# A hybrid decoder block on 8 cores: a separate buffer for the next tile's normalised input, and its v projection around the second norm's transposes

## The edit

The tile's transposed input u gets a buffer of its own, `Fu`. With it, four things move for every tile but the last:

- The next tile's first norm (`head_norm`) and the transposes `tru` move from the up projection to the end of the convolution branch: ACT computes the norm behind its evictions of `ctr`, TensorE transposes between `co` and `wo`, ACT and DVE evict into `Fu`. ACT then waits until all of `tru` are done before it squares the residual rows into `xn`.
- The next tile's v is projected in the tile before: its first half between `wo` and `tru2`, its second between `tru2` and `ua`. The first half's three evictions move from ACT to DVE, the second's stay on ACT, behind their evictions of `tru2`.
- The weight order follows: the v pieces stand between those of `wo` and `ua`. Tile 0 projects its v ahead of k.
- The evictions of `tru` no longer wait for POOL's halo copy; ACT's evictions of `ctr` wait for that of the tile before. ACT's early call of a logarithm (L1030) stays for the last tile alone.

The diff, cut to its core:

```diff
+        names = [nm for nm in full_names[1:] if nm not in v_names]
+        if ti + 1 == NFULL:
+            return names
+        at_v, at_alr = names.index(('ua', 0)), names.index(('dn', 1, 0))
+        return names[:at_v] + v_names + names[at_v:at_alr] + ['alr'] + names[at_alr:]
...
+        Fu = sb("Fu", [128, 8, TTM], BF16)
...
-            def v_proj(g, nb):
-                for gg in range(2):
-                    as_group(('v', g, gg), gg, [('v', gg, 0), ('v', gg, 1)], lambda kc, b: Fm[0][:, kc, :], nb, [4, 4])
+            def v_half(g, gg):
+                if gg == 0:
+                    for cp in range(4):
+                        wait_drained('tru', g, cp)
+                as_group(('v', g, gg), gg, [('v', gg, 0), ('v', gg, 1)], lambda kc, b: Fu[:, kc, :], NB, [4, 4])
...
-                v_proj(g, NB)
...
+                if ti + 1 < NFULL:
+                    head_transposes(ti + 1)
...
                 for gg in range(2):
                     as_group(('wo', g, gg), gg, [('wo', gg, 0), ('wo', gg, 1)], mg_src, NB, [4, 4])
-                transposes('tru2', g, NB, (xn_done, 2 * NB * ti + 2 * NB))
+                if ti + 1 < NFULL:
+                    v_half(g + 1, 0)
+                transposes('tru2', g, NB, (xn_done, 2 * NB * ti + (3 if ti + 1 < NFULL else 2) * NB))
+                if ti + 1 < NFULL:
+                    v_half(g + 1, 1)
...
-                if ti + 1 < NFULL:
-                    head_transposes(ti + 1)
...
+                if ti:
+                    act.wait_ge(u2_tail, ti)
...
-                act.activation(out=st_l[:, 15:16], in_=rmask[:, 1:2], func=AF.Ln)
+                if ti + 1 < NFULL:
+                    head_norm(ti + 1)
+                    evict_transposes('tru', g + 1, NB, R_G1, Fu)
+                    act.wait_ge(*full('tru', g + 1, 3))
+                else:
+                    act.activation(out=st_l[:, 15:16], in_=rmask[:, 1:2], func=AF.Ln)
...
                 evict_transposes('tru2', g, NB, R_G2, Fm[0])
                 if ti + 1 < NFULL:
-                    head_norm(ti + 1)
+                    v_evict(g + 1)
...
+                if more:
+                    evict_transposes('tru', g + 1, NB, R_G1, Fu)
...
                 dve.tensor_scalar(xn[:, 1, :], H[:, 1, :], st_r[:, 1:2], None, ALU.mult)._wait_ge(
-                    rstd_done, base + 1).then_inc(xn_done, 1)
+                    rstd_done, base + 1 + more).then_inc(xn_done, 1)
+                if more:
+                    v_evict(g + 1)
                 evict_transposes('tru2', g, NB, R_G2, Fm[0])
...
-                if ti + 1 < NFULL:
-                    dve.wait_ge(u2_tail, ti + 1)
-                    evict_transposes('tru', g + 1, NB, R_G1, Fm[0])
```

More of the change, by code:

```diff
@@ L154, in tile_names @@
     def tile_names(ti):
[L156 to L160, removed]
+        names = [nm for nm in full_names[1:] if nm not in v_names]
[3 more added lines that the diff above has]
+        return names[:at_v] + v_names + names[at_v:at_alr] + ['alr'] + names[at_alr:]
+    order = [pid[n] for n in v_names + ['alr'] + v_names] + [pid[n] for ti in range(NFULL) for n in tile_names(ti)]
+    first_use = [p not in order[:i] for i, p in enumerate(order)]
     with ExitStack() as stack:
@@ L431, in alpha_proj @@
                 for k in range(8):
-                    ins = pe.matmul(psb[u.b][0:16, 0:TT], wp[:, k, 0:16], Fm[0][:, k, 0:TT],
+                    ins = pe.matmul(psb[u.b][0:16, 0:TT], wp[:, k, 0:16], Fu[:, k, 0:TT],
                                     start=(k == 0), stop=(k == 7))
@@ L446, in k_proj @@
                         u = take('k', g, 2 * i + jc)
-                        ws_matmul(u, wp, jc, Fm[0], TT)
+                        ws_matmul(u, wp, jc, Fu, TT)
                     ws_piece_done(u)
-            def v_proj(g, nb):
-                for gg in range(2):
-                    as_group(('v', g, gg), gg, [('v', gg, 0), ('v', gg, 1)], lambda kc, b: Fm[0][:, kc, :], nb, [4, 4])
+            def v_half(g, gg):
[3 more added lines that the diff above has]
+                as_group(('v', g, gg), gg, [('v', gg, 0), ('v', gg, 1)], lambda kc, b: Fu[:, kc, :], NB, [4, 4])
             def kT_block(g, b):
@@ L596, in head_transposes @@
             def head_transposes(ti):
-                transposes('tru', ti, NB, (xn_done, 2 * NB * ti + NB))
+                transposes('tru', ti, NB, (xn_done, 2 * NB * ti + (0 if ti else NB)))
             for ti in range(NFULL):
@@ L606, in tensor_program @@
                     alpha_proj(0, TT)
+                    v_half(0, 0)
+                    v_half(0, 1)
                 k_proj(g, TT)
@@ L611, in tensor_program @@
                         u = take('q', g, 2 * i + jc)
-                        ws_matmul(u, wp, jc, Fm[0], TT)
+                        ws_matmul(u, wp, jc, Fu, TT)
                     ws_piece_done(u)
-                v_proj(g, NB)
                 def r_proj(gg):
-                    as_group(('r', g, gg), gg, [('r', gg, 0), ('r', gg, 1)], lambda kc, b: Fm[0][:, kc, :], NB, [4, 4])
+                    as_group(('r', g, gg), gg, [('r', gg, 0), ('r', gg, 1)], lambda kc, b: Fu[:, kc, :], NB, [4, 4])
                 def c_proj(nm, gg):
-                    as_group((nm, g, gg), gg, [(nm, gg, 0), (nm, gg, 1)], lambda kc, b: Fm[0][:, kc, :], NB, [4, 4])
+                    as_group((nm, g, gg), gg, [(nm, gg, 0), (nm, gg, 1)], lambda kc, b: Fu[:, kc, :], NB, [4, 4])
                 def gates(nm, pieces_of):
@@ L901, in ready @@
                     if b == 0 and ti:
-                        act.wait_ge(*full('tru2', g - 1, 3))
+                        act.wait_ge(*full('trog', g - 1, 3))
                     return (x_in[g % 2], 16) if g < 2 else (x_sw[g % 2], 16 * (g // 2))
@@ L926, in scalar_program @@
             head_norm(0)
-            evict_transposes('tru', 0, NB, R_G1, Fm[0])
+            evict_transposes('tru', 0, NB, R_G1, Fu)
             p_evict_transposes(NPT)
@@ L939, in scalar_program, with v_evict @@
                     alpha(0, TT, NB, True)
-                for gg in range(2):
+                def v_evict(g):
                     for b in range(NB):
-                        u = U['v', g, gg, b]
-                        act.activation(out=vt[:, b, gg * 512:(gg + 1) * 512], in_=psb[u.b][:, 0:512],
-                                       func=AF.Copy)._wait_ge(*full('v', g, gg, b)).then_inc(drained[u.b], 1)
+                        u = U['v', g, 1, b]
+                        act.activation(out=vt[:, b, 512:1024], in_=psb[u.b][:, 0:512],
+                                       func=AF.Copy)._wait_ge(*full('v', g, 1, b)).then_inc(drained[u.b], 1)
+                if ti == 0:
+                    v_evict(0)
                 def r_evict(gg):
@@ L1065, in scalar_program @@
                 if ti + 1 < NFULL:
-                    act.wait_ge(u2_tail, ti + 1)
-                if ti + 1 < NFULL:
-                    evict_transposes('tru', g + 1, NB, R_G1, Fm[0])
                     alpha(g + 1, TT, NB, True)
@@ L1210, in vector_program, with v_evict @@
                 base = NPT + 1 + ti * 3
+                more = 1 if ti + 1 < NFULL else 0
+                def v_evict(g):
+                    for b in range(NB):
+                        u = U['v', g, 0, b]
+                        dve.tensor_copy(vt[:, b, 0:512], psb[u.b][:, 0:512])._wait_ge(
+                            *full('v', g, 0, b)).then_inc(drained[u.b], 1)
                 if ti == 0:
                     scans(0, TT)
+                    v_evict(0)
                 k_evict(g, TT)
@@ L1346, in vector_program @@
                         scans(g + 1, TT)
-                last = ti + 1 == NFULL
                 if ti == 0:
@@ L1351, in vector_program @@
                     dve.scalar_tensor_tensor(H[:, b, :], H[:, b, :], st_r[:, b:b + 1], fgb[:, :], ALU.mult,
-                                             ALU.mult)._wait_ge(rstd_done, base + (2 if last else 3)).then_inc(y_ready, 1)
+                                             ALU.mult)._wait_ge(rstd_done, base + 2 + more).then_inc(y_ready, 1)
         def gpsimd_program(pool):
@@ L1402, in gpsimd_program @@
                 pool.tensor_scalar(xn[:, 2, :], hb[g % 2][:, 2, :], st_r[:, 2:3], 0.0, ALU.mult, ALU.add)._wait_ge(
-                    rstd_done, NPT + 1 + ti * 3 + 1).then_inc(xn_done, 1)
+                    rstd_done, NPT + 1 + ti * 3 + (2 if ti + 1 < NFULL else 1)).then_inc(xn_done, 1)
                 pool.tensor_copy(Fh[:, :, 0:2], Fh[:, :, TT:TT + 2])._wait_ge(
@@ L1422, in stream @@
                     n_ = pieces[p][1] * pieces[p][2]
-                    if i < 5 + NP:
+                    if first_use[i]:
                         sp.wait_ge(cast_done[cast_group[p]], cast_total[cast_group[p]])
```

## What the kernel has to compute

```python
u = rms_norm(h, norm_mix_g)
q, k, v, r, a_lr, c_in, g_gla, g_conf = split(u @ w_in)
log_a = log_sigmoid(a_lr @ w_alpha_up + b_alpha) / 16
o = rms_norm(gla_chunked(q * 128**-0.5, k, v, log_a), gla_norm_g) * silu(r)
c = c1 * sigmoid(c2)                       # c_in split in two
c = silu(layer_norm(causal_dwconv(c, 31 taps)))
merged = sigmoid(g_gla) * (o @ w_gla_o) + sigmoid(g_conf) * (c @ w_conf_o)
h = h + merged @ w_out
u = rms_norm(h, norm_ffn_g)
a, bv = split(u @ w_up)
h = h + (silu(causal_dwconv(a, 3 taps)) * bv) @ w_down
y = rms_norm(h, final_norm_g)
```

## Where the time went without the edit

| what | value |
|---|---|
| median of 3 runs | 2877.76 us (2875.52 to 2878.67) |
| the profiled execution's own time | 2878.38 us |
| its span on the slowest core (core 5), first to last instruction | 2876.8 us |
| spans of the other cores | 2865.8 to 2875.2 us |
| TensorE matmuls, share of the span busy | 89% |
| ScalarE, VectorE, GpSimd busy | 46%, 43%, 8% |
| mean granted TensorE clock, core 5 | 0.959 |

### One profiled run, no edit

How to read it: one execution, slowest core, us unless ns; L and a number is a source line. 1 busy time by engine, 2 the same in 40 slices (tenths; PEclk the granted TensorE clock), 3 DMA queues, 4 the chain that set the end, 5 groups by cost and what they waited for, 6 DMA issues and landing times.

```text
span 2876.8 us, 42628 instructions; the slowest of 8 cores (2865.8 to 2876.8 us)
## 1 busy us (share of the span) xinstructions
PE 2551.6 (89%) x14800; PEld 1398.7 (49%) x14800; DVE 1248.1 (43%) x2163; ACT 1319.4 (46%) x2623; POOL 239.3 (8%) x288
## 2 busy tenths in 40 slices
PE   3887705999999999999999899899999999999997
PEld 1443403555555555555555555555554555555553
DVE  3664401534534444444444354453453453444443
ACT  3764402545435435544544544455454454543542
POOL 2331012000100100100100100100100000010010
PEclk9998957999999999999999999999999999999999
DMA  8999999774564565556456457457556456456454
GB/s 172 160 184 149 205 106 160 211 226 152 174 211 163 177 199 178 176 184 211 159 184 227 141 193 228 149 167 237 162 172 224 155 176 225 154 171 211 147 174 150
DMA packets 195052, 518.15 MB, mean 180 GB/s; under 512 B 17697, under 2 KB 77163, under 8 KB 194852
## 3 DMA queue, kind: packets, MB, share of 16 engines
q1 hardware_dynamic: 125428, 445.45, 49.0%
q0 software_dynamic: 69424, 69.97, 15.8%
HBM read 536.56 MB, written 55.61 MB: 206 GB/s over the span
## 4 chain that ended last, share of the span: by engine, by line
PE 78%; issue 9%; ACT 6%; POOL 2%; DVE 2%; DMA 2%; SPq 0%; DVEq 0%; POOLq 0%; ACTq 0%
PE ps L381 41%; PE ps L401 29%; PE ps L423 2%; POOL wsc L1363 1%; ACT xn L981 1%; DVE xc L1273 1%; DMA px<-xp 1%; ACT pxn L851 1%; POOL xn L1402 1%; PE ps L553 1%; PE ps L674 1%; PE ps L675 1%; PE ps L432 0%; DMA wsl<-wsc 0%; DVE pcum L1142 0%
## 5 line engine op out<-in xcount | busy, mean ns | idle before, releaser
L381 PE MATMUL ps<-Fm,wsl 128*128 128x384 bf16 (+1 forms) x7392 | 1251.6, 330 | 15.2 <-DVE Fm L1104 9.3
L381 PEld LDWEIGHTS ps<-Fm,wsl 128*128 128x128 bf16 x7392 | 725.0, 98 | 528.3 <-issue 48.0
L401 PE MATMUL ps<-wsl,Fm 128*128 128x512 bf16 x2640 | 580.7, 379 | 2.1 <-POOL Fm L1400 1.7
L401 PEld LDWEIGHTS ps<-wsl,Fm 128*128 128x128 bf16 x2640 | 257.4, 98 | 302.2 <-issue 3.3
L1051 ACT ACTIVATE a_e<-ps,colv 128x384 f32<-128x384 f32 x242 | 160.9, 669 | 284.1 <-PE ps L381 283.4
L1320 DVE SCALAR_TENSOR_TENSOR a_e<-ps,colv,a_e 128x384 f32<-128x384 f32 x242 | 148.4, 613 | 251.0 <-ACT a_e L1051 250.9
L401 PE MATMUL ps<-wsl,sg 128*128 128x512 bf16 x1056 | 231.5, 379 | 1.6 <-issue 0.9
L423 PE MATMUL ps<-identb,xn 128*128 128x128 bf16 x792 | 65.3, 247 | 175.4 <-POOL xn L1394 110.0
L990 ACT ACTIVATE sg<-ps 128x384 bf16<-128x384 f32 x176 | 85.2, 491 | 283.8 <-PE ps L381 283.6
L401 PEld LDWEIGHTS ps<-wsl,sg 128*128 128x128 bf16 x1056 | 102.8, 98 | 123.7 <-issue 4.6
L1035 ACT ACTIVATE xn<-hb 128x512 bf16<-128x512 f32 x66 | 41.6, 630 | 245.4 <-DVE hb L1308 239.2
(11 more groups left out here) (159 smaller groups left out, 2597.1 us busy)
## 6 DMA issues: line engine op xcount, KB each, us to landing
wsl<-wsc SPq DMA_DIRECT2D x796, 512.0 KB, 3.6
y<-hb POOLq DMA_DIRECT2D x11, 1536.0 KB, 11.7
px<-xp SPq DMA_DIRECT2D x8, 2048.0 KB, 20.3
wsc<-w_in POOLq DMA_DIRECT2D x28, 512.0 KB, 49.1
hb<-xf POOLq DMA_DIRECT2D x9, 1536.0 KB, 11.2
wsc<-w_up POOLq DMA_DIRECT2D x22, 512.0 KB, 40.4
wsl<-wsc SPq DMA_DIRECT2D x22, 256.0 KB, 2.9
wsc<-w_down POOLq DMA_DIRECT2D x10, 512.0 KB, 62.6
```

The source lines that it names most:

```text
L381: ins = pe.matmul(psb[u.b][:, 0:TT], wp[:, k, jc * 128:(jc + 1) * 128], src[:, k, 0:TT], start=(k == 0), stop=(k == 7))
L401: ins = pe.matmul(psb[us[b].b][:, 0:512], src[:, b * 128:(b + 1) * 128], wp[:, kk, :], start=(kc == 0), stop=(last and kk == nk - 1))
```

## Expected

TensorE, holding 78% of the chain that ended last, was taken as the bound. -67.5 - 10.2 + 10.2 + 3 + 1.7 = -62.8 us from 2878.38 gave 2815.6, forecast as 2815 us (chance 0.81), range 2803 to 2842.

## Timing with the edit

Change in run time: -2.4%.

The changed kernel takes 2806.86 us (median of five runs) against 2875.52 us for the kernel before in the same comparison. The ratio is **0.9761**, 95% interval 0.9747 to 0.9775. The profiled execution took 2805.88 us; its slowest core, core 3, spans 2804.3.

A forecast was written before the change was run, and what follows sets the result against it.

The forecast's parts named there:

- What it removes: Between `wo` and `ua`: TensorE's waits, slow transposes and pipeline emptying go, 6.75 us a tile, 67.5 us over ten tiles.
- The 10.2 us of `ua` starts at the low clock: Up projection `ua`: 10.2 us lost over 11 tiles where it starts at low clock, counted as gained.
- The pause at the scores: Tile's start without v: TensorE waits for q's last eviction, 1.02 us a tile, 10.2 us lost in ten tiles.
- Tile 0's weight stream: Between `wo` and `ua` in tile 0, casts still landing: 3 us charged once for the weight queue.
- The spells of low clock: Convolution stage: tiles with low clock assumed to go from six to seven of ten, 1.7 us lost.
- The two clock terms: Low-clock starts of `ua`, 10.2 us gained, and low clock in the convolution stage, 1.7 us lost, added in the sum.
- ACT's early norm: `head_norm` behind the evictions of `ctr`: next rows normed near 1620.1, 8.6 us of slack before `tru`.
- the weight stream: Rival, `wo` to `ua`: weights become the bound and waits return, 52 us if all, 2841 if half; chance 0.08.
- the low clock at the scores: Rival: the new pause lets the clock fall through both halves of r, 104 us more, 2919; chance 0.04.
- the late norm: Rival of no change, before `tru`: ACT's next norm comes 15 us late and the gain goes, about 2877; chance 0.03.
- Transposes that hold the clock down: Rival: `tru2` stays at 2.72 us by itself, 1.22 x 10 of the gain is lost, 2827; chance 0.04.

The follow-up runs named there:

- e5: Changed kernel with only the first half of v moved back to the tile's start, between q and the scores; ratio 0.9978 to the kernel before.
- e1: Changed kernel with all of v back at the tile's start; `Fu`, early norm and early `tru` stay; 2868.67 us, ratio 0.9988 to the kernel before.
- e2: Changed kernel with only the second half of v moved back to the tile's start; 2803.17 us, ratio 0.9758 to the kernel before.
- e3: Changed kernel with four weight slots in place of five; 2807.40 us, ratio 0.9783 to the kernel before.
- e9: e6 with one of four gate pieces `gc` moved ahead of the transposes `trog`; 2751.68 us, ratio 0.9556 to the kernel before.
- e6: Changed kernel with r's first half ahead of the scores and ACT's first convolution reciprocal root earlier; 2771.09 us, ratio 0.9663 to the kernel before.
- e4: Changed kernel with r's first half ahead of the scores, attention output one group later; 2800.60 us, ratio 0.9736 to the kernel before.

## Looking back

### Why the prediction came out as it did

The way and the range were right: 2815 forecast, 2807 measured. The four signs that it named came: one wait left for the norm rows, `tru2` at 1.50 us in ten tiles, DVE's wait for the scores at 0.6 us or less, and a wait for q's evictions of 0.8 us, in 11 tiles rather than ten, since tile 0's v moved too. By its own steps:

- **What it removes**, 6.75 us a tile: right. `wo` to `ua` shows no wait and no slow transposes, and the first half of v covers the rows with 1.1 us to spare (1.0 forecast). e5 shows that this half carries it, e1 that the buffer by itself does not. The claim that the second half covers 1.03 us was too small: e2 measured 1.38 at full clock.
- **The 10.2 us of `ua` starts at the low clock**: gained in tiles 1 to 9. The last tile, which the change leaves with its wait, lost 2.3 us to one after the change (61.74 of wait for its last `ua`, 59.47 before).
- **The pause at the scores**, 1.02 us a tile: in the right place, a little small. It is 1.17: the scores start 0.86 us late, less than forecast, and 0.31 more goes between scores and transposes of k, which I had not priced. In a tile without spells, removal less pause were to give 5.73 us; tile 5 gives 225.23 - 1.65 - 217.80 = 5.78. The two errors are small and the net is right.
- **Tile 0's weight stream**, 3 us: its wait between norm rows and last `ua` is 66.26 against 63.09 in later tiles, 3.2 longer. TensorE's timeline around that stretch lists waits for weights of 0.48, 0.69 and 0.85 us, 2.0 of the 3.2; that weights cause the rest is not shown.
- **The spells of low clock**, the term that was mis-sized: seven tiles of ten assumed, 1.7 us lost; four came, 3.3 us gained, 5.0 in all. Its reason, that the slowest core has the most spells, did not hold: before the change core 7 has ten and core 5, the slowest, six.
- **The two clock terms were summed as if each stood alone**, and they do not. Tile 7 of the kernel before, which has no spell, by TensorE, POOL and the table of stretches:

```profile
2092.24 1.68 PE L423 MATMUL ps<-identb,xn 128*128 128x128 bf16 x24 [4.18 <-POOL xn L1402]
...
2153.08 0.20 POOL L1404 COPY Fm<-Fm 128x16 bf16<-128x16 bf16 x1 [61.10 <-PE ps L381]
```

```profile
2094.50:2100.00 5.50, 4.84 (x16) 2.30 (x17) 0.20 (x1) 5.40 (x11) 0.00 (x0) 0.50 0.00 0
```

Its transposes are nearly at full speed, its `ua` starts at 0.50, and its wait for the last `ua` is 1.63 us longer than that of tile 5, which has a spell. Of tiles 1 to 9 on all eight cores, 72 in all, 48 have a spell and no longer wait, 20 a wait longer by over 1.5 us and no spell, 4 both, and none neither: before the change every tile lost clock in one place or the other. After it no tile of the 72 has a longer wait, and 31 have a spell. On the profiled cores the two terms cost 20.1 us before (6 x 1.65 + 10.2) and 8.9 after (4 x 1.65 + 2.3). That is 11.2 gained, where the sum had 8.5. Why fewer tiles have a spell once the pause is gone is not shown.
- **What is left of the difference** comes from the start: against a forecast of 62.8 us the two profiled executions differ by 72.5, and POOL ends the casts at 450.2 us after the change and 454.4 before. Spells and casts are 9.2 of the 9.7 us between; the smaller terms above and some 3 us ahead of tile 0's `ua`, which I could not split, cancel nearly. The 4.2 us of the casts are luck as far as the runs show: the cores of one execution differ by more (442.2 to 454.4 before, 434.5 to 450.2 after). By the medians the two kernels differ by 68.7 us, 5.9 more than forecast.
- **ACT's early norm** ends at 1580.27, 7.5 us ahead of `tru`, where I counted 8.6: a table load of 1.28 us that I had left out. Nothing waited for it.

Of the rivals, the weight stream is refuted by e3, the low clock at the scores by the clock of 1.00 there, the late norm by its 7.5 us. Transposes that hold the clock down are refuted by `tru2`, where 24 of them run at 1.00 in 1.50 us. The Trainium skill ("TensorE: Matmul & The Clock Gate", Part 4: PE-mode transpose) has the full clock not engage for them. The trace disagrees: between dense matmuls it stays at 1.00 through `tru2`.

What makes the spells come in the convolution stage is settled only in part. With the stage's waits covered (e9) none is left on any core; that is shown, for one execution of one kernel. Covering them also shortens the tile, from 214.8 us in e6 to 213.1, and no run parts the two. Why the same waits bring nine spells in e4 and four in the changed kernel is open. These tiles differ by 1.2 us in length, and the few kernels here show no simple order.

### What to carry to other kernels

A pause of the busiest engine costs its length and, where the clock falls, the slow work behind it: here 4.18 us of waiting cost over 6. Fill it with work that needs nothing from the pause, and ask what that work covered where it stood; here that was 1.17 us at the scores, and another group of matmuls could stand there as well. Count a term that depends on where a tile falls in time with its full range, since another edit moves it; and look over all tiles and cores whether two such terms exclude each other before adding them.

### What the runs showed of the hardware that was not expected

A wait removed can be followed by slow work elsewhere. e4 took 1.23 us from every tile, and the convolution stage, which it left as it was, fell to the low clock in nine tiles of ten where four had fallen. When the last waits of that stage were covered, all spells went, on all eight cores. And the place where the low clock comes is not fixed to the pause, even within one kernel: behind the same 4.18 us of the kernel before, the transposes took 2.72 us in tile 5 and `ua` ran at 1.00, while in tile 7 they took 1.68 and `ua` started at 0.50.
